# Input projections of a second attention block: seven products of half blocks in place of eight, with sums of weights on GpSimd

### What does this kernel compute?

```python
def second_block(x, c, w_ada, b_ada, g_mix, w_in, g_dil_out, g_sb_out, w_out, ...):
    ...
        h = _modulate(_rmsnorm(x, g_mix[layer]), shift_mix, scale_mix)
        qkv = h @ w_in[layer]
        q_d, k_d, v_d, q_s, k_s, v_s = jnp.split(
            qkv, [D_DIL, 2 * D_DIL, 3 * D_DIL, 3 * D_DIL + D_SB, 3 * D_DIL + 2 * D_SB], axis=-1)
        ...
        o_dil = _dilated_mixture(heads_d(q_d), heads_d(k_d), heads_d(v_d)).reshape(b, s, D_DIL)
        o_sb = _stick_breaking_attention(heads_s(q_s), heads_s(k_s), heads_s(v_s)).reshape(b, s, D_SB)
        mixed = jnp.concatenate([_rmsnorm(o_dil, g_dil_out[layer]),
                                 _rmsnorm(o_sb, g_sb_out[layer])], axis=-1)
        x = x + gate_mix[:, None, :] * (mixed @ w_out[layer])
        ...
```

### Which lines change?

The first 256 query columns are computed as before, in four whole groups. Everything else is cut into pieces of 256 columns. A piece is seen as a 2 x 2 matrix of half blocks (features in two halves of 512, columns in two halves), the tokens likewise, and the product is formed by Strassen's method in Winograd's variant: seven products over 512 features in place of eight. Queries and keys: seven pieces whose products are four matmuls of 128 x 128 x 512 each. Values: eight pieces (two column halves of 256 each, for four pairs of token tiles) whose products are four matmuls of 128 x 128 x 256. GpSimd makes four sums of weight half blocks for each load (s1 to s4), VectorE makes four sums of `hT` once (t1 to t4). Products 1, 6 and 7 accumulate in the same PSUM bank and ScalarE copies it to SBUF after each of them; product 3 accumulates on the bank of product 5 after VectorE has read it; VectorE adds the copies to the other banks and stores the result.

Weights come in twelve loads of 256 columns through three slots. The kept copies and the sums take the room of the gate rows, of `acc` and of the table `dil`, so `dil` is loaded behind the value pieces of the second attention, and the gate rows and their biases are loaded when the last projection is done; GpSimd adds them ahead of its work in the pairs stage.

```diff
@@ -1244,26 +1244,6 @@
     sync_mod_row(k, 9)
-def sync_gate_row(k, n, gb, c0):
-
-    Q, s, A = k.nc.sync, k.s, k.A
-    Q.wait_ge(s["v_cmb"].sem, 16)
-    for job in (8, 9):
-        wait_sent(k, Q, job)
-    if n:
-        Q.wait_ge(s["v_row"].sem, 1)
-    Q.dma_start(gb[:, :], bcast(k.GR[n])).then_inc(*s["d_rowb"].up(16))
-    Q.dma_start(k.acc[:, :], bcast(A["b_ada_2"][0, c0:c0 + 1024])).then_inc(*s["d_rowb"].up(16))
-
-
-def vector_gate_row(k, n, gb):
-    V, s = k.nc.vector, k.s
-    V.wait_ge(s["d_rowb"].sem, 64 + 32 * n)
-    V.tensor_tensor(gb[:, :], gb[:, :], k.acc[:, :], ALU.add).then_inc(*s["v_row"].up())
...
+Piece = namedtuple("Piece", "what a x load")
+LOADED = (0, 1, 2, 3, 4, 5, 6, 10, 11, 7, 8, 9)
+PARTS2 = [Piece("q", 0, 0, 0), Piece("q", 0, 1, 1), Piece("k", 0, 0, 2), Piece("k", 0, 1, 3)]
+PARTS2 += [Piece("v", 0, i, 4) for i in range(4)] + [Piece("q", 1, 0, 6)] + [Piece("v", 1, i, 7) for i in range(4)]
+PARTS2 += [Piece("q", 1, 1, 9), Piece("k", 1, 0, 10), Piece("k", 1, 1, 11)]
+NG = len(PARTS2)
+WHOLE = ((0, 0), (1, 0), (0, 1), (1, 1))
+TURNS = "1265743"
+PRODUCTS = [(0, 0), (0, 1), (1, "1"), (1, "2"), (0, 2), (0, 3)] + [(1, t) for t in TURNS[2:]]
+PRODUCTS += [(g, t) for g in range(2, NG) for t in TURNS]
+MADE = {what: n + 1 for n, what in enumerate(PRODUCTS)}
+COPIES = [(0, 0), (0, 1), (1, "1"), (0, 2), (0, 3), (1, "6"), (1, "7")]
+COPIES += [(g, t) for g in range(2, NG) for t in "167"]
+COPIED = {what: n + 1 for n, what in enumerate(COPIES)}
+SUMMED = {(g, t): 4 * (g - 1) + n + 1 for g in range(1, NG) for n, t in enumerate("2543")}
+MIXES = [g for g in range(1, NG) if PARTS2[g].what != "v" or PARTS2[g].x == 0]
+MIXED = {(g, t): 4 * n + j + 1 for n, g in enumerate(MIXES) for j, t in enumerate("5673")}
+LN_BEFORE = 4 + 3 * NT
+CLEARED = 56
+def mixes_of(g):
+    return max(m for m in MIXES if m <= g)
+def second_bank(g, turn):
+    return {"1": 4, "6": 4, "7": 4, "2": 5, "5": 0, "3": 0, "4": 1}[turn] + 2 * (g % 2)
+def whole_bank(n):
+    return (4, 5, 0, 1)[n]
 def second_views(k):
@@ -2249,13 +2251,45 @@
         v.qT.append(blk[:, 0:4096].rearrange("p (c t) -> p c t", c=4))
         v.kT.append(blk[:, 4096:8192].rearrange("p (c t) -> p c t", c=4))
         v.v2.append(va.rearrange("p (i n) -> p i n", i=NT))
+    v.w = [k.R2[:, 2048 * u:2048 * u + 2048].rearrange("p (k n) -> p k n", k=8) for u in range(3)]
+    v.t1, v.t2, v.t4 = (r.rearrange("p (k t) -> p k t", k=4)
+                        for r in (k.R2[:, 6144:8192], k.R5[:, 0:2048], k.R5[:, 2048:4096]))
+    v.t3 = k.hT[:, 0:4, 512:1024]
     return v
-def second_dst(v, a_, what, x, hf):
-    if what == "v":
-        return v.v2[a_][:, x, :]
-    return (v.qT if what == "q" else v.kT)[a_][:, x, 512 * hf:512 * hf + 512]
+def second_features(k, g):
+    v, part = second_views(k), PARTS2[g]
+    m = Shared()
+    w = v.w[part.load % 3]
+    if part.what == "v":
+        n, w0, w1 = 256, w, v.w[(part.load + 1) % 3]
+    else:
+        n, w0, w1 = 128, w[:, :, 0:128], w[:, :, 128:256]
+    m.a11, m.a12, m.a21, m.a22 = w0[:, 0:4, :], w0[:, 4:8, :], w1[:, 0:4, :], w1[:, 4:8, :]
+    m.s1, m.s2, m.s4 = (r[:, 0:4 * n].rearrange("p (k n) -> p k n", k=4) for r in (k.g1b, k.acc, k.g2b))
+    m.s3 = m.a21
+    return m
+def second_kept(k, g):
+    if PARTS2[g].what == "v":
+        return {"1": k.R6[:, 0:256], "6": k.R6[:, 256:512], "7": k.R6[:, 512:768]}
+    return {"1": k.g1b[:, 512:1024], "6": k.g2b[:, 512:1024], "7": k.acc[:, 512:1024]}
+def second_dst(k, g, f, h):
+    v, part = second_views(k), PARTS2[g]
+    if part.what == "v":
+        return v.v2[part.a][:, part.x + 4 * h, 256 * f:256 * f + 256]
+    return (v.qT if part.what == "q" else v.kT)[part.a][:, 2 * part.x + f, 512 * h:512 * h + 512]
+def second_width(g):
+    return 256 if PARTS2[g].what == "v" else 512
...
@@ -2267,80 +2301,187 @@
 def vector_second(k):
     V, s = k.nc.vector, k.s
     v = second_views(k)
+    ts = s["v_ln"]
+    def summed(g, turn, kept, f, h):
+        V.wait_ge(s["p_qk"].sem, MADE[g, turn])
+        V.wait_ge(s["a_qk"].sem, COPIED[g, kept])
+        dst, o = second_dst(k, g, f, h), k.ps[:, second_bank(g, turn), 0:second_width(g)]
+        if PARTS2[g].what == "q":
+            i_ = V.scalar_tensor_tensor(dst, o, 0.125, second_kept(k, g)[kept], ALU.mult, ALU.add)
+        else:
+            i_ = V.tensor_tensor(dst, o, second_kept(k, g)[kept], ALU.add)
+        i_.then_inc(*s["v_qk"].up())
+    V.wait_ge(s["a_tr"].sem, 24)
+    V.wait_ge(s["v_tr"].sem, 24)
+    V.tensor_tensor(v.t1, k.hT[:, 0:4, 512:1024], k.hT[:, 0:4, 0:512], ALU.subtract).then_inc(*ts.up())
+    V.wait_ge(ts.sem, LN_BEFORE + 1)
+    V.tensor_tensor(v.t2, k.hT[:, 4:8, 512:1024], v.t1, ALU.subtract).then_inc(*ts.up())
+    V.wait_ge(ts.sem, LN_BEFORE + 2)
+    V.tensor_tensor(v.t4, k.hT[:, 4:8, 0:512], v.t2, ALU.subtract).then_inc(*ts.up())
+    for g in range(1, NG):
+        if PARTS2[g] == Piece("v", 0, 0, 4):
+            second_rows_stored(k, V)
+        summed(g, "2", "1", 0, 0)
+        if g == 1:
+            V.wait_ge(s["p_qk"].sem, MADE[0, 3])
+            V.tensor_tensor(v.t3, k.hT[:, 4:8, 512:1024], k.hT[:, 0:4, 512:1024], ALU.subtract).then_inc(*ts.up())
+        summed(g, "5", "7", 1, 1)
+        summed(g, "4", "7", 1, 0)
+        summed(g, "3", "6", 0, 1)
 def scalar_second(k):
     S, s = k.nc.scalar, k.s
     S.wait_ge(s["v_xg"].sem, 8)
+    for g, turn in COPIES:
+        S.wait_ge(s["p_qk"].sem, MADE[g, turn])
+        if g == 0:
+            f, h = WHOLE[turn]
+            S.mul(second_dst(k, 0, f, h), k.ps[:, whole_bank(turn), :], 0.125).then_inc(*s["a_qk"].up())
+            continue
+        if g >= 2:
+            last = {"1": "2", "6": "3", "7": "4"}[turn]
+            S.wait_ge(s["v_qk"].sem, SUMMED[g - 1, last])
+        o = k.ps[:, second_bank(g, turn), 0:second_width(g)]
+        if PARTS2[g].what == "q":
+            i_ = S.mul(second_kept(k, g)[turn], o, 0.125)
+        else:
+            i_ = S.copy(second_kept(k, g)[turn], o)
+        i_.then_inc(*s["a_qk"].up())
+def gpsimd_second(k):
+    G, s = k.nc.gpsimd, k.s
+    gs = s["g_clr"]
+    for g in MIXES:
+        m, part = second_features(k, g), PARTS2[g]
+        for n in range(part.load, part.load + (2 if part.what == "v" else 1)):
+            G.wait_ge(s[f"d_w{n % 3}"].sem, 112 + 16 * (n // 3))
+        if g >= 2:
+            G.wait_ge(s["p_qk"].sem, MADE[g - 1, "5"])
+            G.wait_ge(s["v_qk"].sem, SUMMED[g - 1, "2"])
+        G.tensor_tensor(m.s1, m.a21, m.a22, ALU.add).then_inc(*gs.up())
+        if g >= 2:
+            G.wait_ge(s["v_qk"].sem, SUMMED[g - 1, "4"])
+        G.wait_ge(gs.sem, gs.n)
+        G.tensor_tensor(m.s2, m.s1, m.a11, ALU.subtract).then_inc(*gs.up())
+        G.tensor_tensor(m.s3, m.a11, m.a21, ALU.subtract).then_inc(*gs.up())
+        if g >= 2:
+            G.wait_ge(s["p_qk"].sem, MADE[g - 1, "3"])
+            G.wait_ge(s["v_qk"].sem, SUMMED[g - 1, "3"])
+        G.wait_ge(gs.sem, CLEARED + MIXED[g, "6"])
+        G.tensor_tensor(m.s4, m.a12, m.s2, ALU.subtract).then_inc(*gs.up())
 def tensor_second(k):
     T, s = k.nc.tensor, k.s
+    v = second_views(k)
     tensor_between(k, range(4))
     T.wait_ge(s["v_tr"].sem, 20)
     T.wait_ge(s["a_tr"].sem, 20)
+    def landed(n):
+        T.wait_ge(s[f"d_w{n % 3}"].sem, 112 + 16 * (n // 3))
+    def whole(n):
+        f, h = WHOLE[n]
         for kk in range(8):
+            i_ = T.matmul(k.ps[:, whole_bank(n), :], v.w[0][:, kk, 128 * f:128 * f + 128],
+                          k.hT[:, kk, 512 * h:512 * h + 512], start=kk == 0, stop=kk == 7)
+        i_.then_inc(*s["p_qk"].up())
+    def product(g, turn):
+        part, m = PARTS2[g], second_features(k, g)
+        left = {"1": m.a11, "2": m.a12, "3": m.s4, "4": m.a22, "5": m.s1, "6": m.s2, "7": m.s3}[turn]
+        right = {"1": k.hT[:, 0:4, 0:512], "2": k.hT[:, 4:8, 0:512], "3": k.hT[:, 4:8, 512:1024], "4": v.t4,
+                 "5": v.t1, "6": v.t2, "7": v.t3}[turn]
+        first = turn in "1254"
+        if turn in "5673":
+            T.wait_ge(s["g_clr"].sem, CLEARED + MIXED[mixes_of(g), turn])
+        if turn in "5674" and g == 1:
+            T.wait_ge(s["v_ln"].sem, LN_BEFORE + {"5": 1, "6": 2, "4": 3, "7": 4}[turn])
+        if turn == "1":
+            landed(part.load)
+            if part.what == "v":
+                landed(part.load + 1)
+        if first and g >= 2:
+            if g == 2 and turn in "15":
+                T.wait_ge(s["a_qk"].sem, COPIED[0, 0 if turn == "1" else 2])
+            elif g == 2:
+                T.wait_ge(s["a_qk"].sem, COPIED[0, 1 if turn == "2" else 3])
+            elif turn == "1":
+                T.wait_ge(s["a_qk"].sem, COPIED[g - 2, "7"])
             else:
+                T.wait_ge(s["v_qk"].sem, SUMMED[g - 2, {"2": "2", "5": "3", "4": "4"}[turn]])
+        if turn == "6":
+            T.wait_ge(s["a_qk"].sem, COPIED[g, "1"])
+        if turn == "7":
+            T.wait_ge(s["a_qk"].sem, COPIED[g, "6"])
```

(79 more changed lines are left out.)

### What did one profiled run look like?

How to read it: one execution, slowest core, us unless ns; L and a number is a source line. 1 busy time by engine, 2 the same in 40 slices (tenths; PEclk the granted TensorE clock), 3 DMA queues, 4 the chain that set the end, 5 groups by cost and what they waited for, 6 DMA issues and landing times.

```text
span 3078.8 us, 34999 instructions
## 1 busy us (share of the span) xinstructions
PE 2720.5 (88%) x13368; PEld 1317.0 (43%) x13368; DVE 1137.1 (37%) x2863; ACT 654.4 (21%) x1621; POOL 304.4 (10%) x395
## 2 busy tenths in 40 slices
PE   3999999999958999999779999999999389989972
PEld 2456944444533343333334444555545234334421
DVE  5223927364352222212160002777743512222214
ACT  3214710000211111110050002556532111111111
POOL 1000000000001111101110000222400111111102
PEclk9999999999968999999989999999999599999986
DMA  7221014545039999999861000000000599999997
GB/s 284 109 76 55 2 55 164 177 142 175 34 143 342 389 354 333 390 373 359 305 227 62 28 28 1 28 28 27 16 31 33 203 371 376 372 368 346 375 389 291
DMA packets 197709, 605.18 MB, mean 197 GB/s; under 512 B 56992, under 2 KB 99496, under 8 KB 148264
## 3 DMA queue, kind: packets, MB, share of 16 engines
q1 hardware_dynamic: 140952, 531.32, 45.9%
q0 software_dynamic: 56592, 71.62, 7.2%
HBM read 554.58 MB, written 47.98 MB: 196 GB/s over the span
## 4 chain that ended last, share of the span: by engine, by line
PE 74%; DMA 12%; DVE 10%; issue 2%; ACT 2%; SPq 1%; POOL 0%; DVEq 0%; POOLq 0%; ACTq 0%
PE ps L1804 16%; DMA R<-in_w_up 9%; PE ps L1766 7%; PE ps L979 7%; PE ps L2323 7%; PE ps L2320 4%; PE ps L473 4%; PE ps L1215 3%; PE ps L983 3%; PE ps L2786 2%; PE ps L479 2%; PE ps L2564 2%; PE ps L2568 1%; PE ps L1737 1%; PE ps L785 1%
## 5 line engine op out<-in xcount | busy, mean ns | idle before, releaser
L1804 PE MATMUL ps<-R 128*64 128x512 f32 (+1 forms) x3872 | 651.7, 533 | 66.2 <-DMA R<-in_w_up 60.2
L1804 PEld LDWEIGHTS ps<-R 128*64 128x64 f32 (+1 forms) x3872 | 214.6, 130 | 422.4 <-issue 382.2
L1766 PE MATMUL ps<-R 128*64 128x512 f32 (+1 forms) x1936 | 309.8, 509 | 1.8 <-DVE R L1628 1.8
L979 PE MATMUL ps<-R 128*128 128x512 f32 x512 | 225.5, 599 | 5.6 <-DMA R<-in_w_in 5.1
L2323 PE MATMUL ps<-R 128*128 128x512 f32 x512 | 220.5, 592 | 1.6 <-DVE R L2145 1.6
L1691 ACT ACTIVATE R<-ps,small 128x64 f32<-128x64 f32 (+1 forms) x256 | 87.3, 421 | 603.7 <-PE ps L1737 603.7
L1766 PEld LDWEIGHTS ps<-R 128*64 128x64 f32 (+1 forms) x1936 | 107.1, 126 | 189.0 <-issue 172.3
L1656 DVE TENSOR_TENSOR R<-ps,R 64x512 f32<-64x512 f32 (+1 forms) x97 | 59.8, 617 | 332.1 <-PE ps L1804 211.8
L1628 DVE COPY R<-ps 128x256 f32<-128x256 f32 (+1 forms) x97 | 38.0, 392 | 341.3 <-PE ps L1748 341.3
L979 PEld LDWEIGHTS ps<-R 128*128 128x128 f32 x512 | 97.6, 192 | 129.4 <-issue 122.8
L1705 ACT ACTIVATE R<-ps 64x512 f32<-64x512 f32 (+1 forms) x97 | 52.5, 541 | 463.5 <-PE ps L1804 463.5
(11 more groups left out here) (326 smaller groups left out, 3528.5 us busy)
## 6 DMA issues: line engine op xcount, KB each, us to landing
R<-in_w_gate SPq DMA_DIRECT2D x128, 1024.0 KB, 19.0
R<-in_w_up SPq DMA_DIRECT2D x128, 1024.0 KB, 21.5
R<-in_w_down SPq DMA_DIRECT2D x128, 1024.0 KB, 22.4
R<-in_w_ada SPq DMA_DIRECT2D x40, 1024.0 KB, 5.4
R<-in_w_in SPq DMA_DIRECT2D x13, 2048.0 KB, 13.3
YE<-R POOLq DMA_DIRECT2D x42, 256.0 KB, 19.4
R<-in_w_ada SPq DMA_DIRECT2D x4, 2048.0 KB, 15.5
XR<-in_x SPq DMA_DIRECT2D x16, 512.0 KB, 10.7
```

The costliest lines, as they stand in the source:

```text
L979: i_ = T.matmul(o, wv[:, kk, cols], k.hT[:, kk, tk], start=kk == 0, stop=kk == 7)
L1766: i_ = T.matmul(k.ps[r * j:r * j + r, 5 + b % 2, 0:n], v.hT[b % 2][:, c:c + r], w[:, kk % 2, n * j:n * j + n], start=kk == 0, stop=kk == 3)
L1804: i_ = T.matmul(hidden_out(k.ps[P0 + r * j:P0 + r * j + r, b % 2, 0:n], r), x_, hidden_columns(w, r, j), start=kk == 0, stop=kk == 7)
```

### How fast was the old version?

| | |
|---|---|
| time, median of 3 runs | 3078.66 us (3078.64 to 3082.62) |
| profiled execution, span | 3078.8 us |
| TensorE busy, whole span | 2720.5 us (88%) |
| VectorE, ScalarE, GpSimd busy | 37%, 21%, 10% |
| the stretch 1590 to 1902 us (projections): TensorE busy | 312.00 of 312.00 us |
| the same stretch: VectorE, ScalarE, GpSimd busy | 21.33, 24.54, 0.00 us |
| the same stretch: granted TensorE clock, DMA share | 1.00, 0.13 |

### What happened to the run time?

Run time went down by 1.0%.

The changed kernel takes 3047.91 us (median of 4 runs, 3043.91 to 3050.79) against 3078.65 us before: a ratio of 0.9897, 95% interval 0.9883 to 0.9911, 30.7 us less. The two profiled executions differ by 29.5 us (3049.3 and 3078.8).

| stretch | before, us | after, us | difference |
|---|---|---|---|
| start to the first of the last transposes | 1559.36 | 1560.88 | +1.5 |
| from there to the last projection product | 342.9 | 311.1 | -31.8 |
| pairs stage, to the first output product | 347.7 | 349.3 | +1.5 |
| output product to the end | 828.8 | 828.1 | -0.7 |

A forecast was written before the change was run, and what follows sets the result against it. The prediction took the projections to be bound by TensorE alone. From 3078.7 us it took off 37.8 us for removed products and added a 5 us stall at the end, giving 3046 us, range 3039 to 3062.

The forecast's parts named there:

- 44 products of 0.858 us removed, 37.8 us: Projections: 384 products become 340 equivalents if 256-column products cost half, so 37.8 us leaves the path.
- records of 256 columns at half price: Value pieces: a 256-column record takes 215 ns if weight loads keep up, expected since 128 x 128 transposes take 0.122 us.
- The added sums and copies are hidden in the pieces: Projection pieces: elementwise work mostly hidden; tightest wait, product 3, about 0.59 + 0.69 us against 3.4 us, values about half.
- The feared wait of 0.45 us at each of the 105 short products: Projections: handover or weight-load waits cost 47 us, giving 3093 us with the 5 us stall; chance of slower 0.06.
- Nothing is lost at the start: Projections: no start loss in the sum; GpSimd's sums, 1.3 us for 512 elements, have a 24 us piece or a tail.
- Late gate rows stall the pairs stage by 5 us: After projections: transfers about 10 us, two sums about 2.5 us each; running sums start some 16 us after, stalling TensorE about 5.

### Why was the prediction right?

The main cause: the projections are bound by TensorE's record time alone, and the change takes 44 of 384 products off it. With the eighth product of every piece put back and all the rest of the change kept, the kernel took 3088.18 us in place of 3047.91, and the part of the stage behind its four whole groups grew by 34.4 us, exactly the TensorE time of the products added there. The forecast of 3046 us (3039 to 3062) came within 2 us, but a term of 5.6 us was missing from its sum and another was 3.4 us too large; they nearly cancelled, so that the forecast came this close is in part luck.

1. *44 products of 0.858 us removed, 37.8 us.* Right to half a microsecond. It needed records of 256 columns at half price, each with a new 128 x 128 operand: they take 215.8 ns against 429 of 512 columns, so 448 of them cost 0.5 us more than half.

2. *The added sums and copies are hidden in the pieces.* Right. Through 258.07 us of products TensorE is busy for 258.06 us at a granted clock of 1.00, though VectorE, ScalarE and GpSimd are busy for 34, 23 and 49 us beside it. The tightest handover, a copy of 0.37 us and a sum of 0.42 us, has 1.7 us. The feared wait of 0.45 us at each of the 105 short products did not occur.

3. *Nothing is lost at the start.* This step failed; it looked for waits inside a piece only. GpSimd's sums for the first piece begin as soon as the weights land, while VectorE still sums the experts' rows of tiles 5 to 7 on the path. The two took turns: VectorE's operation of 1,024 elements went from 1.3 to 2.2 us and GpSimd's from 1.27 to 2.25 us, as if each waited for the end of the other's. VectorE's norms came 2.8 us later (26.0 us in place of 23.2), and TensorE, idle for 3.9 us in place of 1.1, found its clock at 0.50: the next transposes took 3.7 us in place of 1.9 and the first product 4.4 in place of 3.4. Together 5.6 us. With those four sums moved behind VectorE's work its norms came as before (23.2 us), and the stretch to the last product fell from 311.1 to 306.3 us. VectorE's delay is shown to come from the sums: two other kernels that keep them early, one with the eighth product put back and one without the biases of the gate rows, show 2.1 and 1.8 us of it. The clock's part, some 2.8 of the 5.6 us, is not: without the biases, a change that acts only behind the projections, the clock stayed full and the stretch took 307.6 us.

   The Trainium skill has this in the page "SBUF — State Buffer", section "Who interferes with whom": a VectorE instruction with two SBUF inputs contends with a GpSimd instruction that reads SBUF, and the port pair that the two engines share is an exclusive lock. The trace agrees: the operations alternate every 2.2 us, longer than either takes alone (1.3 and 1.27 us) and somewhat less than both together.

4. *Late gate rows stall the pairs stage by 5 us.* Right in kind, too large: 1.6 us. The rows landed after 10.2 us and the sums took 4.7, as estimated (10 and 5). The error was in what follows. The running sums before stood as one row of 2.21 us for two copies, read as the price of the work; alone they take 0.52 us, and VectorE's long two-input operation ran beside them before. With the biases left out the copies ran beside it again and took 2.22 us. So TensorE read `acc` 15.1 us after the products, not some 18, against 13.5 before.

The sum of what was measured: 37.8 saved, less 0.5, 5.6 and 1.6 us, is 30 us; the two profiled executions differ by 29.5 us and the median times by 30.7. The 5.6 us is that of the profiled execution, the slowest of four (3050.79 us).

### What carries over to other kernels?

Here one engine was busy without a gap at full clock, and an algebraic cut of its work was worth its full time, because every added sum and copy fitted behind a product; for another kernel, check the shortest product against the longest handover. Look for the price at the borders of the stage: here a helper that started early slowed another engine's work that was still on the path. A wait of one engine that is set by its data alone (here GpSimd, when the weights land) is worth tying to the end of the neighbour's critical work. Here that took one semaphore wait and gave back the 1.8 to 2.8 us that VectorE had lost; the stretches of 311.1 and 306.3 us differ by more, through the clock.

### What did the runs show of the hardware that was not expected?

VectorE and GpSimd, both adding two SBUF operands, do not slow each other in proportion but take turns, and the wait shows inside the recorded duration: 2.2 us rows in place of 1.3, and one VectorE operation of 128 elements that took 2.42 us in place of 0.29 because a GpSimd sum of 1,024 elements was running.

TensorE's clock made the same start cost different amounts. After 3.9 us of idleness it was granted 0.50 for the next 3.7 us. With the eighth product put back, the same early sums left it idle for 3.2 us, it was granted 0.53 and the transposes took 3.45 us. In the run without the gate biases it was idle for 3.1 us, stayed at 1.00, and the transposes took 2.0 us (chain of waits of the last two runs: start us, us, what):

```profile
1584.35 3.45 PE ps L405 x16
...
1580.32 2.03 PE ps L405 x16
```

What decides between the two is not shown here. Such dips move a stage by 1.6 to 2.8 us from one execution to the next, which is as much as some of the terms above, so these were read at marks inside the stage and not from its length.
